# The last tile of the second FFN taken block by block, with its closing layer norm regrouped on VectorE

### What does this kernel compute?

```python
h = modulate(x, sh3, sc3)
y = (silu(h @ w_gate) * (h @ w_up)) @ w_down          # D_FF = 2816 = 22 * 128 -> D_MODEL = 1024
x = layer_norm(ALPHA * x + 0.5 * g3[:, None, :] * y, ln3_g, ln3_b)

def layer_norm(x, g, b):
    mu = mean(x, axis=-1); var = mean(square(x - mu), axis=-1)
    return (x - mu) * rsqrt(var + eps) * g + b
```

### What does the change do?

In the last tile only, the loop over (column half, block) becomes a loop over (block, column half): both halves of block 31, then both halves of block 32. The three weight pieces of the second half are therefore taken when the first block reaches its second half, and the pieces of both halves are given back in the second block. The blocks of the last tile get `last_tail` in place of `ln_tail`: the statistics of a half are taken as soon as that half is added, and the affine part is (x - mean) * gamma, then * rstd + beta, as two fused VectorE passes on each half of 512 columns. ScalarE no longer takes part, and GpSimd only computes the power. Each half is stored by a DMA of its own (256 KB), the first one issued by SyncE and the second by ScalarE.

```diff
--- before.py
+++ after.py
@@ -1244,30 +1244,53 @@
                 if t + 1 < NT2:
                     S.spawn(c_pre(t + 1, ()), 1)
                 yield from until(("C", t, 21), "ln3")
-                for h in range(2):
-                    ws = []
+                last = t == NT2 - 1
+                ws = [[], []]
+                for h, b in ([(h, b) for b in range(nb) for h in range(2)] if last else [(h, b) for h in range(2) for b in range(nb)]):
+                    gb = blocks[b]
+                    while len(ws[h]) < 3:
+                        ws[h].append((yield from next_w()))
+                    bk = yield from take(FB)
                     for s in range(3):
-                        ws.append((yield from next_w()))
-                    wvs = [w.ap.rearrange("p (a b) -> p a b", b=512) for w in ws]
-                    for b, gb in enumerate(blocks):
-                        bk = yield from take(FB)
-                        for s in range(3):
-                            n = 8 if s < 2 else 6
-
-                            def mm(e, s=s, n=n, bk=bk, b=b, wv=wvs[s]):
-                                for i in range(n):
-                                    fc = s * 8 + i
-                                    ins = e.matmul(bk.f[:], lhsT=aT2.ap[:, fc, b * 128:(b + 1) * 128], rhs=wv[:, i, :], start=(fc == 0),
-                                                   stop=(fc == NFC - 1))
-                                return ins
-                            yield Op("pe", mm, [ws[s].buf] + aT2.bufs[s * 8:s * 8 + n], [bk.buf], n * mm_n(512))
-                            if b == nb - 1:
-                                WR.give(ws[s])
-                        S.spawn(add_evac(bk, x2[gb], h, ("ev3", gb, h)), 0)
-                        if h == 1:
-                            def store(x, gb=gb):
-                                return dmaq("sp", out_c[(gb - 1) * 128:gb * 128, :], x.ap, x.sem(), [x.buf], [], 524288)
-                            S.spawn(after(ln_tail(x2[gb], ln3, EPS_POST, ("out", gb), store), ("ev3", gb, 0), ("ev3", gb, 1)), 1)
+                        n = 8 if s < 2 else 6
+
+                        def mm(e, s=s, n=n, bk=bk, b=b, wv=ws[h][s].ap.rearrange("p (a b) -> p a b", b=512)):
+                            for i in range(n):
+                                fc = s * 8 + i
+                                ins = e.matmul(bk.f[:], lhsT=aT2.ap[:, fc, b * 128:(b + 1) * 128], rhs=wv[:, i, :], start=(fc == 0),
+                                               stop=(fc == NFC - 1))
+                            return ins
+                        yield Op("pe", mm, [ws[h][s].buf] + aT2.bufs[s * 8:s * 8 + n], [bk.buf], n * mm_n(512))
+                        if b == nb - 1:
+                            WR.give(ws[h][s])
+                    S.spawn(add_evac(bk, x2[gb], h, ("ev3", gb, h)), 0)
+                    if last and h == 0:
+                        S.spawn(last_tail(x2[gb], gb), 1)
+                    elif h == 1 and not last:
+                        def store(x, gb=gb):
+                            return dmaq("sp", out_c[(gb - 1) * 128:gb * 128, :], x.ap, x.sem(), [x.buf], [], 524288)
+                        S.spawn(after(ln_tail(x2[gb], ln3, EPS_POST, ("out", gb), store), ("ev3", gb, 0), ("ev3", gb, 1)), 1)
+
+        def last_tail(x, gb):
+            st, B_st = yield from take(st_ring)
+            s2, B_s2 = yield from take(st_ring)
+            B_h = [P.buf(f"half{gb}_{h}") for h in range(2)]
+            for h in range(2):
+                yield from until(("ev3", gb, h))
+                yield Op("dve", lambda e, h=h: e.bn_stats(out=st[:, h * 6:h * 6 + 6], in_=x.ap[:, h * 512:(h + 1) * 512]), [x.buf], [B_st], 0.69)
+            yield Op("dve", lambda e: e.bn_aggr(out=st[:, 12:14], in_=st[:, 0:12]), [B_st], [B_st], 0.21)
+            yield Op("dve", lambda e: e.tensor_scalar_add(out=s2[:, 14:15], in0=st[:, 13:14], scalar1=EPS_POST), [B_st], [B_s2], 0.15)
+            yield Op("pool", lambda e: e.tensor_tensor(out=s2[:, 14:15], in0=s2[:, 14:15], in1=mhalf[:, 0:1], op=ALU.pow), [B_s2, B_mh], [B_s2], 0.6)
+            for h in range(2):
+                v, g = x.ap[:, h * 512:(h + 1) * 512], ln3[0].ap[:, h * 512:(h + 1) * 512]
+                yield Op("dve", lambda e, v=v, g=g: e.scalar_tensor_tensor(out=v, in0=v, scalar=st[:, 12:13], in1=g, op0=ALU.subtract, op1=ALU.mult),
+                         [x.buf, B_st, ln3[0].buf], [B_h[h]], 0.69)
+            for h in range(2):
+                v, b = x.ap[:, h * 512:(h + 1) * 512], ln3[1].ap[:, h * 512:(h + 1) * 512]
+                yield Op("dve", lambda e, v=v, b=b: e.scalar_tensor_tensor(out=v, in0=v, scalar=s2[:, 14:15], in1=b, op0=ALU.mult, op1=ALU.add),
+                         [B_h[h], B_s2, ln3[1].buf], [B_h[h]], 0.69)
+                yield dmaq(("sp", "act")[h], out_c[(gb - 1) * 128:gb * 128, h * 512:(h + 1) * 512], v, P.new_sem(f"d_out{gb}_{h}"), [B_h[h]], [], 262144)
+                out_events.append(S.last)
 
         def m_main():
             yield from until("casts", ("msc", 2), ("msc", 3), ("t1", 10, "hT"))
```

### What did one profiled run look like?

How to read it: one execution, slowest core, us unless ns; L and a number is a source line. 1 busy time by engine, 2 the same in 40 slices (tenths; PEclk the granted TensorE clock), 3 DMA queues, 4 the chain that set the end, 5 groups by cost and what they waited for, 6 DMA issues and landing times.

```text
span 2347.5 us, 41522 instructions; the slowest of 8 cores (2335.3 to 2347.5 us)
## 1 busy us (share of the span) xinstructions
PE 2248.8 (96%) x13720; PEld 1267.9 (54%) x13832; DVE 1444.8 (62%) x2924; ACT 767.1 (33%) x1556; POOL 392.1 (17%) x321
## 2 busy tenths in 40 slices
PE   1999999999999999999999999999999999999997
PEld 1554555555555556644555555555555555555565
DVE  5464465664564352388667676767686858585753
ACT  2521222222222232343343434343343433333321
POOL 0022320220110110012211111111111111111110
PEclk9999999999999999999999999999999999999999
DMA  9963889976573122043655454546464646454656
GB/s 303 321 227 110 167 195 207 196 187 168 165 221 97 61 82 81 13 159 126 238 176 187 179 196 168 210 157 220 142 227 148 225 153 219 159 204 165 215 192 212
DMA packets 122834, 415.48 MB, mean 177 GB/s; under 512 B 27264, under 2 KB 49536, under 8 KB 101120
## 3 DMA queue, kind: packets, MB, share of 16 engines
q1 hardware_dynamic: 87920, 397.45, 50.0%
q0 software_dynamic: 33696, 14.62, 5.4%
q10 hardware_dynamic: 1008, 0.76, 0.2%
HBM read 385.33 MB, written 56.10 MB: 188 GB/s over the span
## 4 chain that ended last, share of the span: by engine, by line
PE 85%; DVE 5%; DMA 4%; issue 3%; SPq 1%; ACT 1%; POOL 0%; DVEq 0%; POOLq 0%; ACTq 0%
PE ps L1237 25%; PE ps L497 24%; PE ps L1260 13%; PE ps L603 8%; PE ps L1046 3%; PE ps L1016 2%; PE ps L1166 2%; PE ps L1164 2%; DMA t_arena<-x_c 2%; PE ps L442 2%; PE ps L578 1%; DMA t_arena<-w_ada_t 1%; SPq L367 1%; DVE t_stt L388 1%; PE ps L1135 1%
## 5 line engine op out<-in xcount | busy, mean ns | idle before, releaser
L497 PE MATMUL ps<-t_arena 128*128 128x384 bf16 x3872 | 641.7, 329 | 22.5 <-ACT t_arena L424 18.0
L1237 PE MATMUL ps<-t_arena 128*128 128x384 bf16 (+1 forms) x3872 | 636.8, 322 | 1.2 <-DVE t_arena L426 1.2
L497 PEld LDWEIGHTS ps<-t_arena 128*128 128x128 bf16 x3872 | 380.2, 98 | 279.6 <-issue 29.2
L1237 PEld LDWEIGHTS ps<-t_arena 128*128 128x128 bf16 x3872 | 373.1, 98 | 244.7 <-issue 22.3
L392 POOL TENSOR_TENSOR t_stt<-t_stt,t_mhalf 128x1 f32<-128x1 f32 x195 | 121.6, 623 | 1482.2 <-DVE t_stt L391 1442.7
L399 ACT ACTIVATE t_arena<-t_arena,t_stt 128x1024 f32<-128x1024 f32 (+1 forms) x195 | 241.4, 1239 | 330.7 <-DVE t_stt L394 315.2
L488 DVE TENSOR_TENSOR t_arena<-ps,t_sg 128x384 bf16<-128x384 f32 x242 | 134.3, 556 | 308.0 <-PE ps L497 293.9
L1260 PE MATMUL ps<-t_arena 128*128 128x512 bf16 x1366 | 305.0, 379 | 2.3 <-issue 0.2
L388 DVE BATCH_NORM_STATS2 t_stt<-t_arena 128x6 f32<-128x512 f32 x390 | 269.7, 691 | 44.0 <-DMA t_arena<-x_c 17.3
L603 PE MATMUL ps<-t_arena 128*128 128x512 bf16 x1286 | 288.5, 381 | 7.0 <-DVE t_arena L550 4.0
L527 POOL TENSOR_TENSOR t_arena<-t_arena 128x1024 f32<-128x1024 f32 x97 | 233.8, 2411 | 360.5 <-DVE t_arena L526 348.3
(11 more groups left out here) (84 smaller groups left out, 1502.5 us busy)
## 6 DMA issues: line engine op xcount, KB each, us to landing
t_arena<-scr_gu SPq DMA_DIRECT2D x121, 1024.0 KB, 6.7
t_arena<-scr_d SPq DMA_DIRECT2D x44, 1024.0 KB, 5.9
t_arena<-w_ada_t SPq DMA_DIRECT2D x72, 512.0 KB, 9.4
t_arena<-x_c SPq DMA_DIRECT2D x66, 512.0 KB, 5.9
t_arena<-scr_x SPq DMA_DIRECT2D x65, 512.0 KB, 6.3
t_arena<-ffn_w_gu SPq DMA_DIRECT2D x44, 512.0 KB, 11.3
t_arena<-ffn_w_down SPq DMA_DIRECT2D x44, 512.0 KB, 5.6
scr_x<-t_arena SPq DMA_DIRECT2D x33, 512.0 KB, 3.2
```

The source lines that it names most:

```text
L497: ins = e.matmul(bk.f[:, 0:T], lhsT=w.ap[:, kc, gu, s2 * 128:(s2 + 1) * 128], rhs=hT.ap[:, kc, 0:T], start=(kc == 0), stop=(kc == 7))
L1237: ins = e.matmul(bk.f[:, 0:T], lhsT=wv[:, kc, gu, s2 * 128:(s2 + 1) * 128], rhs=hTc.ap[:, kc, 0:T], start=(kc == 0), stop=(kc == 7))
```

### What were the times without the change?

| what | value |
|---|---|
| time, median of 3 executions | 2352.4 us (2349.47 to 2356.58) |
| profiled execution: its time | 2349.09 us |
| profiled execution: span of the slowest core (core 4) | 2347.5 us |
| spans of the other cores | 2335.3 to 2346.6 us |
| mean granted TensorE clock of the cores | 0.991 to 0.996 of full speed |
| TensorE matmul busy | 2248.8 us, 96% of the span |
| VectorE / ScalarE / GpSimd busy | 62% / 33% / 17% of the span |
| chain that ended last: share on TensorE matmul | 85% |
| chain that ended last: share on line 1260 | 13% |

### What was predicted before the run?

The prediction took TensorE to bound the kernel up to its last matmul, with everything behind it on the path. A 6.2 us shorter tail less about 1.5 us of weight waits gave net 4.7 us: 2347.6 us, range 2343.5 to 2351.

### What happened to the run time?

Change in run time: -0.28%.

| | median | fast runs against the kernel before |
|---|---|---|
| before | 2353.07 us (21 runs) | |
| with the change | 2347.47 us (21 runs) | ratio 0.9972, 95% interval 0.9965 to 0.9979 |

The medians are over all executions; the ratio leaves out seven (four before, three after) that ran 2% to 18% longer, in the chip's slow state.

The account below looks back on a forecast made before the run.

Parts of the forecast that it names:

- All of the work behind TensorE lies on the path, and shortening it moves the end by as much: Behind the last down products: 14.4 us, all on the path; the end moves from 2347.5 to 2341.3, 6.2 us earlier.
- The passes: Block 32's closing layer norm: add until 2333.9, subtract passes 0.69 us each mostly covering the power, closing passes ending near 2338.1.
- The store, priced at the 3.2 us of the old whole store: After the last pass: the final store takes 3.2 us to the end, putting the end at 2341.3.
- Block 31's tail out of the way of block 32's: Last tile: block 31's tail moves ahead of block 32's last products, so nothing collides with the final tail; no separate size.
- TensorE waits about 1.5 us for weights: Last tile's second half: third piece wanted at about 2322.3, landing at 2323.9; later products move by about 1.5 us.
- The slower case that the forecast named: Second-half loads land 15.2 us after issue; TensorE waits 7 us until 2329.4, time near 2353 us.
- the outcome to which the forecast gave 0.73: Whole kernel: time within 0.3% of the kernel before, chance 0.73.
- the one to which it gave 0.22: Whole kernel: faster by over 0.3%, chance 0.22.

### Why was the prediction nearly right, and which terms were off?

The forecast took 6.2 us off what stands behind TensorE's last product, gave 1.5 us back to waits for weights, and so came to a net of 4.7 us.

The main cause of the outcome is the shorter closing layer norm behind TensorE's last product. In the kernel before, the slowest core spent 14.3 us between the start of the last add and the end of its span, a stretch of passes on three engines and a store, each waiting for the one before; with the change it is 7.2 us. With the new closing layer norm alone, in the old order by column halves, the stretch was 7.22 us in the mean of the cores and the kernel's ratio 0.9965 (0.9951 to 0.9979): the whole gain. With the order by blocks alone, the ratio was 1.0011 (1.0001 to 1.0021): no gain, rather a small loss. Of the 7.14 us, the passes behind the power give 3.88, the collision with block 31's passes 2.07, the statistics taken early 0.80 and the store 0.76; the power comes 0.37 later.

**All of the work behind TensorE lies on the path, and shortening it moves the end by as much: right.** The forecast cut it from 14.3 to 8.1 us (last add at 2333.2, end at 2341.3); it became 7.2.

**The passes: right.** The forecast had 4.9 us from the last add to the end of the last pass; 4.71 us were measured. The largest part is behind the power: the old product by the reciprocal deviation, the ScalarE pass, gamma and beta took 5.46 us with their hand-overs between engines; what is left of the four fused half passes there takes 1.59 us, since the two that subtract the mean run while GpSimd computes the power. The power ended at 2340.23 and the subtract passes at 2340.50, so the cover was complete. The power itself was put at the old 0.55 us and took 0.92, which was hidden in this way.

**The store, priced at the 3.2 us of the old whole store: mis-sized.** It measured 2.49 us in the mean of the cores. With one whole store per block put back into the change, the same stretch took 3.05 us. Storing by halves thus saves 0.56 us, and another 0.2 us lies between a whole store behind the old GpSimd pass (3.27 us) and one behind the VectorE pass.

**Block 31's tail out of the way of block 32's: the reading was right, the credit went to the wrong part.** The collision cost 2.07 us: with the order by blocks alone the tail fell from 14.34 to 12.27 us. But the forecast took the order to be what removes it. With the new closing layer norm alone, in the old order, the tail is just as short, because block 31 is then finished 0.04 us before block 32's last add begins. The order by blocks had nothing left to remove.

**TensorE waits about 1.5 us for weights: right, in the size and in the piece.** The forecast set the landing of the last load, the third piece of the second half, against the time at which the order by blocks wants it, 4.75 us earlier than before. It gave that load the shortest landing time of the six, 9.7 us, without a reason, and on that core it was indeed this load's. The stretch of the last tile's down products grew from 19.53 to 20.99 us in the mean of the cores, by 1.46, and by up to 2.5 us on one. On the slowest core TensorE stood longest, 1.69 us, before the second piece, and on five cores already the first piece was late; but the third piece set the end. On all eight cores the last add began 11.26 to 11.30 us after the third piece had landed. It landed 9.72 us after TensorE's first load of weights for these products in the mean (8.23 to 10.60); with no wait it would have had to be there after 8.1 us (19.37, the stretch without any wait, less 11.26). The slower case that the forecast named, a landing 15.2 us after the issue, did not come: it was 7.9 to 10.2 us.

The two terms together give 7.1 - 1.5 = 5.7 us in the traces, where the forecast had 4.7, the difference being mainly the store (0.7 us) and the passes (0.2 us). The timed ratio gives 6.6 us (4.9 to 8.2), the medians 5.6: the forecast gain of 4.7 us lies just below the interval. That the forecast time of 2347.6 us met a median of 2347.47 is in part luck, since the runs of the comparison had a median of 2353.07 for the kernel before and not 2352.4. The gain of 0.28% also lies close to the 0.3% that parts the outcome to which the forecast gave 0.73 from the one to which it gave 0.22, and the interval (0.21% to 0.35%) reaches past it.

Left open: the order by blocks alone came out 0.11% slower, about 2.6 us with an interval of 0.2 to 4.9, where the eight cores of its profiled execution show a mean cost of 0.04 us. The landing of the third piece differs from execution to execution: in the mean of the cores it came 9.62 us after TensorE's first load of weights for the last tile's down products in the kernel before, 9.72 with the change, 10.38 with the order by blocks alone and 10.51 with the new closing layer norm alone. What moves it is not shown, and one profiled execution of each kernel does not tell its mean. Within the order by blocks alone the wait was the largest on the core that ended last; with the change it was not (a stretch of 21.63 us there, 21.86 on another core).

### What carries over to other kernels?

When one engine is busy to the end of its work, look at what stands behind its last instruction: there every pass, hand-over and store is on the path, and a form that is no better in the middle of the kernel can be worth its whole difference there. Split the closing work so that what needs only the first half is done early, and put passes that don't need the slow scalar beside it. Before reordering products to clear a collision, ask when the reordered work wants its streamed inputs, and whether a shorter tail has removed the collision already. Where several inputs come late one after another, look at the landing of the last one: a profile names the longest stop, but here it was the last piece that set the end.

### What did the runs show of the hardware?

**The power on GpSimd took longer beside the fused passes.** On the slowest core of the kernel before, a power of one column took 548 ns in the median of 195, as it did for blocks 31 and 32 (0.55 us). In the change it took 0.92 us both times, and each time VectorE was running its subtract passes, which read the row and gamma. The kernel before shows the same in other places (core 4, timeline):

```profile
228.13 2.08 DVE L526 TENSOR_TENSOR t_arena<-t_arena 128x1024 f32<-128x1024 f32 x1 [1.06 <-ACT t_arena L399]
229.08 1.53 POOL L392 TENSOR_TENSOR t_stt<-t_stt,t_mhalf 128x1 f32<-128x1 f32 x1
```

Of its 195 powers 17 took 0.97 to 1.53 us. Sixteen of these began while a VectorE pass of 1024 columns with both inputs in SBUF was running, and each ended 0.40 to 0.42 us after that pass (above, 230.61 against 230.21); the seventeenth did the same behind a pass with one input (line 799). The other 178 took 0.55 to 0.56 us: none of them began during such a pass, 26 of them ran beside passes with one input in PSUM (line 1207), and in three a pass with both inputs in SBUF began 0.3 to 0.4 us into the power. In the change the first subtract pass ended at 2339.83 and the power at 2340.23, again 0.40 us later. The Trainium skill, GPSIMD Engine Reference, Specifications, says that GpSimd shares its SBUF interfaces with VectorE and contends with VectorE instructions that have two SBUF inputs; these rows agree with that. It cost nothing here, since the subtract passes ended after the power.

**Half a store is not half the time.** From issue to landing 512 KB took 2.6 us and 256 KB 2.1 us, so 256 KB more cost 0.5 us and some 1.6 us do not depend on the size (an estimate from the two). The Trainium skill, SBUF — State Buffer, section on the DMA setup-cost knee, fits 2 us plus the bytes at 436 GB/s, which would be 3.2 and 2.6 us (an estimate from that fit, which the page itself calls an approximation that overstates at middle sizes); the difference between the two agrees to about 0.1 us, the fixed part was about 0.4 us smaller here.

**Two independent half passes follow each other without a gap, dependent ones don't.** The two subtract passes took 1.41 us together and began at 2339.09, while the epsilon instruction before them, which they don't need, ended at 2339.16. The statistics, which need the add before them, began 0.10 us after its end (2337.80 to 2337.90). Running a pass over both halves before the next pass hides that step: the closing passes began at 2340.41, while the second subtract pass ended at 2340.50.
